# Six modulation units of a diffusion backbone step, from row order to turned order

**Profile.** The page is one execution under the profiler, slowest core; times in us unless marked ns, Lnnn a source line. Parts: engine busy times, 40 slices in busy tenths (PEclk is TensorE's granted clock), DMA queues, the critical chain, the costliest instruction groups (busy, mean ns, idle before and its releaser), DMA issues.

```text
span 2331.0 us, 40569 instructions
## 1 busy us (share of the span) xinstructions
PE 2296.1 (99%) x17116; PEld 2061.0 (88%) x17116; DVE 1275.8 (55%) x2230; ACT 925.0 (40%) x1747; POOL 746.3 (32%) x498
## 2 busy tenths in 40 slices
PE   7999999999999999999999999999999999999998
PEld 5888898888989998998988878988889899899897
DVE  4436448744336763763663473685434467647456
ACT  3435345634335331331363352565433444223223
POOL 0321221111433544544422303121113434544442
PEclk9999999999999999999999999999999999999999
DMA  9413232223342324223232142222232322222211
GB/s 315 138 57 111 84 96 64 94 68 100 111 127 73 91 91 127 73 91 123 77 137 74 39 146 68 90 73 78 87 110 82 109 90 73 73 73 74 90 59 68
DMA packets 219794, 221.62 MB, mean 95 GB/s; under 512 B 8470, under 2 KB 187230, under 8 KB 219358
## 3 DMA queue, kind: packets, MB, share of 16 engines
q1 hardware_dynamic: 210887, 193.77, 25.9%
q10 hardware_dynamic: 8727, 25.27, 3.2%
HBM read 209.90 MB, written 9.11 MB: 94 GB/s over the span
## 4 chain that ended last, share of the span: by engine, by line
PE 92%; DVE 3%; ACT 3%; issue 1%; DMA 1%; POOL 1%; SPq 0%; POOLq 0%; DVEq 0%; ACTq 0%
PE ps L891 50%; PE ps L1020 12%; PE ps L1556 10%; PE ps L1478 4%; PE ps L1161 3%; PE ps L1178 2%; PE ps L911 1%; PE ps L1122 1%; PE ps L1137 1%; PE ps L985 1%; POOL w_lo L850 1%; PE ps L1107 1%; PE ps L1143 1%; PE ps L1380 1%; PE ps L902 1%
## 5 line engine op out<-in xcount | busy, mean ns | idle before, releaser
L850 POOL TENSOR_TENSOR w_lo<-raw,w_hi 128x512 fp32r<-128x512 f32 x486 | 736.1, 1544 | 1562.6 <-ACT w_hi L1628 1008.6
L891 PE MATMUL ps<-h_hi,w_hi 128*128 128x320 f32 (+2 forms) x2368 | 615.9, 313 | 0.4 <-POOL w_lo L850 0.4
L891 PE MATMUL ps<-h_hi,w_lo 128*128 128x320 f32 (+2 forms) x2368 | 607.7, 309 | 0.0
L891 PE MATMUL ps<-h_lo,w_hi 128*128 128x320 f32 (+2 forms) x2368 | 607.6, 309 | 0.0
L891 PEld LDWEIGHTS ps<-h_hi,w_hi 128*128 128x128 f32 x2368 | 413.2, 188 | 7.5 <-issue 4.6
L891 PEld LDWEIGHTS ps<-h_lo,w_hi 128*128 128x128 f32 x2368 | 413.5, 188 | 0.2
L891 PEld LDWEIGHTS ps<-h_hi,w_lo 128*128 128x128 f32 x2368 | 413.2, 188 | 0.0
L1628 ACT ACTIVATE w_hi<-raw 128x2048 fp32r<-128x2048 f32 (+2 forms) x110 | 203.7, 1851 | 269.1 <-PE ps L1556 92.5
L1556 PE MATMUL ps<-w_hi,a_hi 128*128 128x512 f32 x440 | 172.6, 392 | 0.6 <-POOL w_lo L850 0.6
L2636 DVE TENSOR_SCALAR conv<-u_pad,vcol 128x642 f32<-128x642 f32 x88 | 90.1, 1024 | 148.9 <-ACT u_pad L2060 147.3
L1556 PE MATMUL ps<-w_lo,a_hi 128*128 128x512 f32 x440 | 171.5, 390 | 0.0
(11 more groups left out here) (345 smaller groups left out, 3478.6 us busy)
## 6 DMA issues: line engine op xcount, KB each, us to landing
raw<-in_w_mod SPq DMA_DIRECT2D x44, 1024.0 KB, 5.1
raw<-in_w_up SPq DMA_DIRECT2D x88, 512.0 KB, 4.9
raw<-in_w_gate SPq DMA_DIRECT2D x32, 1024.0 KB, 5.3
raw<-in_w_in SPq DMA_DIRECT2D x20, 1024.0 KB, 5.1
raw<-in_w_down SPq DMA_DIRECT2D x16, 1024.0 KB, 5.0
w_br<-in_w_branch ACTq DMA_DIRECT2D x8, 1024.0 KB, 4.9
raw<-in_w_out SPq DMA_DIRECT2D x8, 1024.0 KB, 5.2
raw<-in_w_down SPq DMA_DIRECT2D x8, 768.0 KB, 4.4
```

The lines of the kernel that those rows point to most:

```text
L850: ins = nc.gpsimd.tensor_tensor(w_lo[part_slot(li, s)][:, c0:c1], raw[HOME[u]][:, c0:c1], w_hi[part_slot(li, s)][:, c0:c1].bitcast(F32), A ...
L891: ins = mm(out, w_at(w_hl[wi]), at_(x_hl[xi]), start=first and q == 0, stop=final and q == 2)
```

**Starting point.**

| what | value |
|---|---|
| time, median of 3 runs | 2331.81 us (2331.54 to 2332.2) |
| the profiled execution: time, span | 2333.11 us, 2331.0 us |
| TensorE (PE) busy | 2296.1 us, 99% |
| VectorE (DVE) busy | 1275.8 us, 55% |
| ScalarE (ACT) busy | 925.0 us, 40% |
| GpSimd (POOL) busy | 746.3 us, 32% |
| chain that ended last, share of TensorE | 92% |
| stretch 170 to 262 us, with the first layer's window attention: PE busy | 90.41 of 92.00 us |

**Reference program.**

```python
def modulation(cond, w_mod, b_mod):
    m = jax.nn.silu(cond) @ w_mod + b_mod          # w_mod: 1024 x 6144 per layer
    return jnp.split(m[..., None, :], 6, axis=-1)

shift1, scale1, gate1, shift2, scale2, gate2 = modulation(cond, p['w_mod'], p['b_mod'])
h = rmsnorm(x, p['g_mix']) * (1 + scale1) + shift1
...                                                 # four mixers on h: retention, window, differential, latent attention
branches = jnp.einsum('blnc,ncd->blnd', branches, p['w_branch'])
gates = jax.nn.sigmoid((h @ p['w_gate'] + p['b_gate']).reshape(b, l, N_BRANCH, D_MODEL))
mixed = jnp.sum(gates * branches, axis=2) @ p['w_out']
x = x + gate1 * mixed
h2 = rmsnorm(x, p['g_ffn']) * (1 + scale2) + shift2
...                                                 # gated MLP with a convolution of width 3
x = x + gate2 * ...
```

**Modification.** Units 8 to 13 use the form that the other units have. The condition (32 columns, of which two are used) is the held operand in both forms; in the old one 256 weight columns move at a time, in the new one 64, in four groups of partitions, so that VectorE can turn the result in blocks of 32. The six folding items leave the list of the second mixer, ScalarE's copy of the rows and the buffer `mod_row` go, and VectorE takes the unit itself. The items behind a removed one change their bank; empty places stay in the list as empty steps. Cut to its core:

```diff
     if br == 1:
-        return [[gate(10)], [branch(0), gate(11)], [branch(1)], [branch(2), mod(0)], [row(0), branch(3)], [gate(12)],
-                [branch(4), mod(1)], [branch(5), row(1)], [branch(6), mod(2)], [branch(7), row(2)], [branch(8), gate(13)], [branch(9), mod(3)],
-                [row(3)], [branch(10)], [branch(11), mod(4)], [branch(12), row(4)], [], [branch(13), mod(5)], [row(5)],
+        return [[gate(10)], [branch(0), gate(11)], [branch(1)], [branch(2), mod(0)], [branch(3)], [gate(12)],
+                [branch(4), mod(1)], [branch(5)], [branch(6), mod(2)], [branch(7)], [branch(8), gate(13)], [branch(9), mod(3)],
+                [], [branch(10)], [branch(11), mod(4)], [branch(12)], [], [branch(13), mod(5)], [],
                 [gate(14)], [gate(15)], [branch(14)], [branch(15)]]
...
-            if kind == "mod" and q >= DIRECT_MOD:
-                return mod_done, q - 3
-            return {"gate": (g_out, q + 1), "branch": (b_read, q + 1), "mod": (row_done, q - 7), "mod_row": (mod_done, q - 3)}[kind]
+            return {"gate": (g_out, q + 1), "branch": (b_read, q + 1), "mod": (mod_done, q - 3)}[kind]
...
-                def mod_unit(i):
-
-                    w = raw_unit("mod", i)
-                    if i > 8:
-                        pe.wait_ge(row_done.sem, now(row_done, i - 8))
-                    c0 = mod_col(i)
-                    for k in range(KD):
-                        q0 = 32 * (k % 4)
-                        last = mm(ps[q0:q0 + 32, c0:c0 + 256], cond_c[:, k, 2:34], w[:, k, :], start=k < 4, stop=k >= 4)
-                    last.then_inc(mod_mm.sem, 1)
-
...
-                def mod_transpose(i):
-
-                    pe.wait_ge(row_done.sem, now(row_done, i - 7))
-                    pe.wait_ge(mod_done.sem, now(mod_done, i - 4))
-                    for m in range(2):
-                        c0 = mod_t_col(i) + 2 * m
-                        last = mm(ps[:, c0:c0 + 2], mod_row[:, i % 2, m * P:(m + 1) * P], c("fold", 0, 2), start=True, stop=True)
-                    last.then_inc(mod_t.sem, 1)
...
-                    mod_form = mod_direct if item[0] == "mod" and item[1] >= DIRECT_MOD else mod_unit
-                    {"gate": gate_chunk, "branch": branch_chunk, "mod": mod_form, "mod_row": mod_transpose}[item[0]](item[1], **part)
+                    {"gate": gate_chunk, "branch": branch_chunk, "mod": mod_direct}[item[0]](item[1], **part)
...
-                def take_row(i):
-
-                    sc.wait_ge(mod_mm.sem, now(mod_mm, i + 1))
-                    if i > 9:
-                        sc.wait_ge(mod_t.sem, now(mod_t, i - 9))
-                    act_(mod_row[:, i % 2, :], ps[:, mod_col(i):mod_col(i) + 256], ACT.Copy).then_inc(row_done.sem, 1)
-
...
-                def take_mod(i):
-
-                    ve.wait_ge(mod_t.sem, now(mod_t, i - 7))
-                    c0 = mod_t_col(i)
-                    tt(mod[:, 2 * i:2 * i + 2, :], ps[:, c0:c0 + 4].rearrange("p (m w) -> p m w", m=2),
-                       vcol[:, BMOD + 2 * i:BMOD + 2 * i + 2].unsqueeze(2).to_broadcast([P, 2, 2]), ALU.add).then_inc(mod_done.sem, 1)
-
...
-                            if kind == "mod" and q >= DIRECT_MOD:
+                            if kind == "mod":
                                 take_direct(q)
-                            if kind == "mod_row":
-                                take_mod(q)
```

More of the change, by code:

```diff
@@ L243 @@
 EARLY = 10
-DIRECT_MOD = 14
 def fill_order(br):
@@ L251, in fill_order @@
     branch = lambda c: ("branch", 16 * n + c)
-    mod, row = (lambda k: ("mod", at + k)), (lambda k: ("mod_row", at + k))
+    mod = lambda k: ("mod", at + k)
     if br == 1:
-        return [[gate(10)], [branch(0), gate(11)], [branch(1)], [branch(2), mod(0)], [row(0), branch(3)], [gate(12)],
-                [branch(4), mod(1)], [branch(5), row(1)], [branch(6), mod(2)], [branch(7), row(2)], [branch(8), gate(13)], [branch(9), mod(3)],
-                [row(3)], [branch(10)], [branch(11), mod(4)], [branch(12), row(4)], [], [branch(13), mod(5)], [row(5)],
+        return [[gate(10)], [branch(0), gate(11)], [branch(1)], [branch(2), mod(0)], [branch(3)], [gate(12)],
+                [branch(4), mod(1)], [branch(5)], [branch(6), mod(2)], [branch(7)], [branch(8), gate(13)], [branch(9), mod(3)],
+                [], [branch(10)], [branch(11), mod(4)], [branch(12)], [], [branch(13), mod(5)], [],
                 [gate(14)], [gate(15)], [branch(14)], [branch(15)]]
@@ L262, in fill_order @@
     for k, where in enumerate((5, 13, 21, 29) if br == 2 else (5, 13, 21, 29, 35, 41)):
-        items[where:where] = [mod(k), row(k) if at + k < DIRECT_MOD else None]
+        items[where:where] = [mod(k), None]
     if br == 2:
@@ L413, in build @@
         dlam = at("dlam", [P, 4, 32], offset=BASE + 86176)
-        mod_row = at("mod_row", [P, 2, 256], offset=OTR + 17824)
         gs = at("gs", [P, 4, HALF], offset=TMP)
@@ L474, in mod_col @@
             return FILL_BANK[("mod", i)] * BANK
-        def mod_t_col(i):
-            return FILL_BANK[("mod_row", i)] * BANK
         def pair_col(p):
@@ L519, in build @@
         vec_t, vec_done = Signal("vectors_transposed"), Signal("vectors_ready")
-        mod_mm, (row_done, mod_t) = Signal("mod_product", 24), (Signal(n, DIRECT_MOD - 8) for n in ("mod_row_ready", "mod_transposed"))
+        mod_mm = Signal("mod_product", 24)
         ahead_done = Signal("modulation_ahead", 4)
@@ L1820, in attention @@
                         for kind, q in filling(br, i):
-                            if kind == "mod" and q < DIRECT_MOD:
-                                take_row(q)
                             if kind == "gate":
```

**Estimate beforehand.** TensorE was taken to bound the second mixer's attention. Of 4.8 us at most, two thirds of the units gave 3.2 us, less a few tenths for VectorE: 3 us, so 2328.8 us, range 2325.8 to 2332.8.

**Effect.** The kernel needs nearly the same time, 0.15% more.

| | before | after |
|---|---|---|
| time, median of 20 runs | 2331.76 us | 2334.9 us |
| ratio after to before | | 1.0015, 95% interval 1.0009 to 1.0022 |
| span of the profiled execution | 2331.0 us | 2332.7 us |
| second mixer's attention, first layer | 71.04 us | 73.48 us |
| the same, second layer | 71.05 us | 73.47 us |

The change makes the kernel slower by about 3 us. The first part of the page of after shows TensorE busy 6.2 us less than before (2296.1 us) and ScalarE 4.2 us less (925.0 us), VectorE 2.4 us more (1275.8 us). Columns: engine, busy us, share of the span, instructions.

The account below looks back on a forecast made before the run.

Parts of the forecast that it names:

- A unit in turned order: Second mixer's attention, TensorE: the unit with 64 short matmuls holds 1.03 us, against 1.00 us for the row-wise unit's 16 long.
- Removing the folding products: Second mixer's attention, TensorE: 0.40 us net gain per unit, 4.8 us at most over twelve, 3.2 us counted.
- a few tenths: Deduction for VectorE waiting for the unit's product, turning it and adding bias before the next head's maximum; leaves 3 us gain.
- strongest way to the other side: VectorE's in-order wait and turn delay next softmax some 0.6 us per unit: 2337 us; slower by over 0.2%: chance 0.08.
- VectorE's 0.52 us of waiting: VectorE's in-order wait for a turned-order unit, 0.52 us, with the 0.25 us turn behind it, ahead of the next softmax.
- Its one row of a wait: Score product behind one changed unit, said to wait 0.41 us for ScalarE's exponentials; a shorter TensorE item mostly lengthens it.

**Why the prediction was wrong.**

The main cause of the measured 3.1 us (2331.76 to 2334.9 us): in the changed kernel VectorE waits for each modulation unit in the step in which TensorE makes it, turns it and adds the bias, and only then begins the next head's softmax. The scores of the heads behind it wait for that softmax. Their waits grew from 3.1 to 11.6 us. Moving only VectorE's take of the unit behind the next softmax brought these waits to 2.2 us and the time to 2328.04 us, below the kernel before, which took 2331.31 us when measured beside it.

Point by point:

- *A unit in turned order costs TensorE 1.03 us against 1.00 us.* Right: it held TensorE for 1.04 us from its start to the next product (201.12 to 202.16), 64 short matmuls or not.
- *Removing the folding products saves 0.40 us for each unit net, 4.8 us at most, of which about two thirds counts, 3.2 us.* The saving was there, and more of it counted than forecast: with the take moved by one step, the two attentions together were 4.1 us shorter than before.
- *VectorE's new work takes off "a few tenths" of a microsecond in all.* This is the step that failed. Added to the kernel before, with nothing saved, the wait, the turn and the add cost 6.3 us in the two attentions and 6.8 us of the time (2338.12 against 2331.31). The prediction had named the mechanism as its strongest way to the other side (0.6 us for each unit, 7 us less some 2 us saved, 2337 us), but held it unlikely. The price that it put there was nearly right, but by luck: 6.3 us over twelve units are 0.52 us each, of a delay on VectorE of 1.0 us each (7.7 us of waiting in all, and 0.36 us of turn and add per unit), so about half of it came through. The places differ. Around a layer's first unit VectorE does not wait at all in the changed kernel, around the second it is held up for 1.2 us (0.83 us of waiting and 0.37 us of turn and add). TensorE's own waits grew at four places in each layer, by 1.29, 1.09, 0.24 and 1.62 us.
- *What the prediction's reading missed.* It took VectorE's 0.52 us of waiting from the trace of before, from a unit in another mixer, and counted only a few tenths of the delay, with TensorE busy nearly throughout. Its one row of a wait it misread: it took 0.41 us ahead of the scores behind the first changed unit for a wait of these products. They are idle time of the loading of the held operand. TensorE itself was at the unit from 192.32 to 193.32 us, the usual 1.00 us, and the products behind this unit start without idle time in all five traces (before, after and the three experiments). Rows of true waits stood further on in each layer of the kernel before: products of TensorE waited for an exponential for 0.64 us at 212.08 and for 0.91 us at 226.80. They said that the softmax chain was as long as TensorE's own work at some heads, so that a delay on VectorE could reach TensorE. They did not say where it would: the waits grew by 1.09 and 0.24 us there, and by 1.29 and 1.62 us at two places that had not waited. Nor does such a delay count in full: with the wait alone added to the kernel before, VectorE waited 7.7 us for the twelve units and the attentions grew by 3.95 us.

The sum of after is then: 3.9 us less work for TensorE in the two attentions, 8.75 us more idle time, 8.5 us of it (11.6 - 3.1) the scores' waits, so attentions longer by 4.86 us. The time moved by 3.1 us and the profiled span by 1.7 us, both less than 4.86 us. For the span the traces show the rest: two stretches of reduced clock that the profiled execution of before had, and that of after did not. For the medians, whose executions have no trace, it is likely but not shown.

The Trainium skill, in "Perfetto Trace Analysis", section "Identifying the Most-Contended Engine", says that matmul busy time is a poor measure of the distance to the best time, because of the pipelining of matmuls. The traces agree that it misleads, on other grounds: with TensorE's list unchanged it read 2296.1 us before and 2292.5 us with the wait alone, whose trace has two falls of the clock fewer. No run here tests the page's reason. And "DVE: scalar operands, raw-bit mode, write accounting and state across instructions", section "5. Flops that outlive an instruction", says in passing that VectorE's queue is one in-order queue. The trace agrees: the mask, whose scores were ready, stood behind a wait of 0.83 us for something it did not need.

**What to carry to other kernels.**

When work moves to an engine with a list in order, ask what stands behind it in that list, not how long it is: 1.2 us ahead of a softmax cost more than 0.4 us of the bounding engine gave back. Let an engine take a result one step later than it is made, behind what the bounding engine will ask for next; here that turned a loss of 3 us into a gain of 3 us with the same instructions. A bounding engine that is 98% busy in a stretch, but whose few waits there name one chain, has little slack in that chain: here about half of a delay put into it came out as time.

**What the runs showed of the hardware that was not expected.**

In the five traces TensorE's clock falls for a few microseconds at one to three places in the midst of the work, each time behind a short run of narrow products, while the records show TensorE busy. This is the view of windows of the kernel before (stretch us, length, PE busy us and instructions, granted clock, DMA share, GB/s):

```profile
1594.00:1596.00 2.00, 2.00 (x21) 1.00 0.87 330
1596.00:1598.00 2.00, 2.00 (x10) 0.70 0.44 180
1598.00:1600.00 2.00, 2.00 (x7) 0.50 0.00 0
1600.00:1602.00 2.00, 2.00 (x15) 0.95 0.00 0
...
150.00:160.00 10.00, 10.00 (x51) 0.83 0.33 105
```

From 1598 to 1600 us the granted clock was 0.50, which is the level of 1.2 GHz, though by the records TensorE was busy for 2.00 of 2.00 us there and in the stretch ahead at 1.00. What it did ahead is the same each time: a run of ten float32 products (20 records) in which two columns move, about 2.15 us long. The timeline shows it at the fall near 156 us, with products of 512 columns behind it that take 0.42 us and then 0.62 us:

```profile
152.96 2.29 PE L1038 MATMUL ps<-const,ret_sq 128*128 128x2 f32 x20
...
156.14 0.42 PE L1020 MATMUL ps<-w_lo,h_hi 128*128 128x512 f32 x1
156.36 0.62 PE L1020 MATMUL ps<-w_hi,h_lo 128*128 128x512 f32 x1
```

Each of the five programs has four such runs of products, near 153, 443, 1305 and 1595 us. In the five traces all nine falls ahead of the last microseconds of the execution begin within 1.5 us of the end of one of these 20 runs; the other eleven have no fall behind them. The run near 1305 us has one in every trace, the one near 443 us in none, the one near 153 us only in that of before. The profiled execution of after has neither the fall near 156 us nor the one near 1598 us (columns with all engines, as in the rows of the attentions above):

```profile
150.00:160.00 10.00, 10.00 (x58) 8.64 (x57) 1.93 (x3) 2.69 (x3) 2.10 (x2) 1.00 0.33 105
1590.00:1600.00 10.00, 9.93 (x101) 8.85 (x99) 1.05 (x3) 7.08 (x15) 0.00 (x0) 1.00 0.29 100
```

Ten microseconds at 0.83 lose 1.7 us (10 x 0.17). The traces show this price directly: from the end of the second layer's window attention to the end of the span, the three executions with a fall near 1600 us took 927.9 to 928.0 us and the two without it 926.3 us. Two falls cost some 3.4 us: about as much as is missing between the attention of after (4.86 us longer) and its span (1.7 us longer), and between the attention and the span of the kernel with the wait alone (3.95 us and 0.2 us), whose trace has neither of the two. In the runs of that kernel the mean granted clock was 0.999 in seven of the ten compared; in those of before it was 0.998 in all but two of 24. That probably explains its small difference in time, but why the same run of products is followed by a fall in one execution and not in another was not found out. A difference of 2 us in a kernel of this length is therefore better read from the stretch that was changed than from the whole.
